# Hybrid decoder layer: the last head group's mask split between TensorE and DVE, the third tile taken up amid the casts of Wk, and retention's end reordered

**Trace summary.** How to read it: one execution, slowest core, us unless ns; L and a number is a source line. 1 busy time by engine, 2 the same in 40 slices (tenths; PEclk the granted TensorE clock), 3 DMA queues, 4 the chain that set the end, 5 groups by cost and what they waited for, 6 DMA issues and landing times.

```text
span 1465.6 us, 26303 instructions; the slowest of 8 cores (1457.6 to 1465.6 us)
## 1 busy us (share of the span) xinstructions
PE 1410.4 (96%) x7308; PEld 704.2 (48%) x7308; DVE 671.7 (46%) x1043; ACT 629.8 (43%) x2170; POOL 737.3 (50%) x753
## 2 busy tenths in 40 slices
PE   4999999999999899899999999999999999999998
PEld 1445554556665455444444444444444444444443
DVE  3646787565666677666323333302302302302554
ACT  4844444467777788677322222231031031033222
POOL 3747777767767677676312212363063063065454
PEclk9999999999999999999999999999999999999999
DMA  9994465936556988989951221779033033002444
GB/s 258 221 185 98 87 123 123 136 81 122 124 110 128 165 173 160 173 156 161 153 126 49 46 66 43 131 128 144 0 58 58 1 58 58 1 15 39 124 120 123
DMA packets 239485, 158.44 MB, mean 108 GB/s; under 512 B 159600, under 2 KB 217072, under 8 KB 239344
## 3 DMA queue, kind: packets, MB, share of 16 engines
q1 hardware_dynamic: 194800, 108.88, 32.3%
q0 software_dynamic: 44544, 47.88, 24.0%
HBM read 148.09 MB, written 19.14 MB: 114 GB/s over the span
## 4 chain that ended last, share of the span: by engine, by line
PE 84%; DMA 4%; DVE 3%; ACT 3%; issue 3%; POOL 2%; SPq 1%; ACTq 0%; DVEq 0%; POOLq 0%
PE pz L941 48%; PE ps L941 24%; PE pt L941 3%; DMA sb_qT<-sb_qkf 2%; PE po L941 2%; ACT sb_E L1463 1%; POOL sb_kf L1809 1%; DMA sb_wk<-w_in 1%; PE ps L1148 1%; PE po L1168 1%; DVE sb_qkf L1625 1%; ACT pz L1433 1%; DVE sb_tA L1612 1%; PE po L1169 1%; PE po L1010 0%
## 5 line engine op out<-in xcount | busy, mean ns | idle before, releaser
L941 PE MATMUL pz<-sb_wb,sb_hT_own 128*128 128x512 bf16 x1384 | 319.4, 379 | 2.4 <-ACT sb_v L1392 1.4
L1778 POOL TENSOR_TENSOR sb_aT<-sb_rl 128x512 bf16<-128x512 f32 x128 | 133.6, 1046 | 242.9 <-ACT sb_rl L1343 242.7
L941 PE MATMUL ps<-sb_wdn,sb_aT 128*128 128x512 bf16 x1024 | 223.6, 379 | 0.0
L941 PE MATMUL pz<-sb_actT,sb_wu 128*128 128x512 bf16 x1024 | 221.8, 379 | 0.9 <-ACT sb_rl L1343 0.9
L1343 ACT ACTIVATE sb_rl<-pz 128x512 f32<-128x512 f32 x128 | 76.4, 597 | 312.4 <-PE pz L941 308.3
L941 PEld LDWEIGHTS pz<-sb_wb,sb_hT_own 128*128 128x128 bf16 x1384 | 149.0, 111 | 128.2 <-issue 4.3
L1702 DVE TENSOR_TENSOR sb_x_t<-ps,sb_x_t 128x512 f32<-128x512 f32 x64 | 44.3, 692 | 264.1 <-PE ps L941 264.1
L941 PEld LDWEIGHTS pz<-sb_actT,sb_wu 128*128 128x128 bf16 x1024 | 100.1, 98 | 121.9 <-issue 1.3
L941 PEld LDWEIGHTS ps<-sb_wdn,sb_aT 128*128 128x128 bf16 x1024 | 100.2, 98 | 120.8
L1899 POOL TENSOR_TENSOR sb_qkf<-sb_tA,sb_tB 128x512 bf16<-128x512 f32 x69 | 98.1, 1422 | 74.6 <-DVE sb_tB L1614 71.5
L1463 ACT ACTIVATE sb_E<-ps,sb_rsK 128x128 bf16<-128x128 f32 x384 | 104.5, 383 | 40.8 <-PE ps L1148 40.8
(11 more groups left out here) (220 smaller groups left out, 2163.4 us busy)
## 6 DMA issues: line engine op xcount, KB each, us to landing
sb_tab<-atabs SPq DMA_DIRECT2D x69, 128.0 KB, 3.9
scr_att<-sb_ut SPq DMA_DIRECT2D x32, 264.0 KB, 3.2
sb_wb<-w_in POOLq DMA_DIRECT2D x8, 1024.0 KB, 22.1
sb_xt<-x_own SPq DMA_DIRECT2D x16, 512.0 KB, 3.9
sb_wu<-w_up POOLq DMA_DIRECT2D x8, 1024.0 KB, 15.2
sb_wdn<-w_down POOLq DMA_DIRECT2D x8, 1024.0 KB, 19.6
y<-sb_ot SPq DMA_DIRECT2D x15, 512.0 KB, 3.0
sb_wb<-w_in POOLq DMA_DIRECT2D x24, 256.0 KB, 5.0
```

The source lines that it names most:

```text
L941: ins = pe.matmul(out, l, r, start=(i == 0), stop=(i == n - 1))
L1778: pool.tensor_tensor(out=k.aT[:, j, tg * 512:(tg + 1) * 512], in0=k.rl1[u % 2][:], in1=k.rl1[u % 2][:], op=ALU.mult).then_inc(k.e_aT, 1)
```

**Timings so far.**

| what | value |
|---|---|
| time, median of 3 runs | 1467.12 us (1465.41 to 1613.96) |
| profiled execution: time; span of its slowest core | 1466.67 us; 1465.6 us |
| TensorE matmul busy | 1410.4 us (96% of the span) |
| DVE, ScalarE, GpSimd busy | 671.7, 629.8, 737.3 us (46%, 43%, 50%) |
| TensorE busy in 0 to 30 us | 9.87 of 30 us |
| TensorE busy in 230 to 330 us (retention's end, first attention steps) | 93.77 of 100 us |
| TensorE busy in 520 to 600 us (head group of dilation 4) | 73.71 of 80 us |
| TensorE busy in 600 to 700 us (last head group) | 93.87 of 100 us |

**Reference program.**

```python
def hybrid_layer(x, ...):                       # D = 1024, 4 x 4096 tokens
    h = rmsnorm(x, g_mix)
    z = h @ w_in                                # [1024, 9728]
    rq, rk, rv, rg, aq, ak, av, gl = split(z)
    # retention: 4 heads, dk 128, dv 256, chunks of 128 tokens
    y = retention_chunkwise(rotate(rq), rotate(rk) * 128 ** -0.5, rv)
    ret = (silu(rg) * rmsnorm(y)) @ w_ret_out
    # attention: 3 head groups of 4 heads of 128, (window, dilation) = (128,1), (512,4), (2048,16)
    for g, (window, dilation) in enumerate(ATT_PATTERNS):
        # per block of 128 queries (stride = dilation): its own and the previous block of 128 keys
        s = q @ k.T * 128 ** -0.5
        s = where((dist >= 0) & (dist <= w_sub) & (kpos >= 0), s, -inf)
        o_g, lse_g = softmax(s) @ v, log_sum_exp(s)
    att = sum(softmax(lse over g) * o_g) @ w_att_out
    x = x + (sig(gl_r) * ret + sig(gl_a) * att) @ w_o
    x = x + relu(rmsnorm(x) @ w_up) ** 2 @ w_down
    return x + sig(rmsnorm(x) @ w_pg) * (p @ w_pp)
```

**Patch.** In the last head group TensorE adds the mask for heads 0 and 1 alone. The mask of heads 2 and 3 is multiplied into `sb_E` by a DVE `mk` of 512 columns, which waits for all the exponentials of the step, and the second half of `U` waits for it. The planned time of `U` becomes s + 4.2 in all groups (it was 4.5, and 3.4 in the last). At the start the casts of Wk and the k projections of tiles 0 and 1 become events of their own (`wk_cast`, `k0`), and tile 2's normalisation and transposes stand among them. At retention's end `o` and the normalisation events of the last two tiles get later planned times, and `qk_tr` of the last tile stands 0.9 later.

```diff
         if T == NT2 - 1:
             p = b[T - 3]
             ...
+        elif T == 2:
+            ev += [(b[0] - 0.2, "x_sq", T), (b[0] - 0.1, "x_rs", T), (b[0] + 0.05, "x_sc", T)]
         else:
             ...
-            ev += [(h, "x_tr", T), (h + 0.6, "x_cp", T)] if T <= NT else [(n + (11.6 if late else 4.5), "x_dt", T)]
+        if T < NT2 - 1:
+            if T == 2:
+                h = b[0] + 0.25
+            if T == 0:
+                ev += [(b[0] + x, "wk_cast", c) for c, x in enumerate((-0.5, -0.4, -0.1, 0.1))]
+                ev += [(b[0] + 0.1 * c, "k0", c) for c in range(4)]
+            ev += [(h, "x_tr", T), (b[0] - 0.3 if T == 1 else h + 0.6, "x_cp", T)] if T <= NT else [(n + (11.6 if late else 4.5), "x_dt", T)]
...
-                ev += [(s + 12.3 + y, "qk_tr", T), (s + 13.0 + y, "qk_cp", T)]
+                y2 = y + (0.9 if T == NT2 - 1 else 0.0)
+                ev += [(s + 12.3 + y2, "qk_tr", T), (s + 13.0 + y2, "qk_cp", T)]
...
-                ev += [(f + 0.5, "s", T), (f + 1.7, "mt", T), (f + 6.4, "o", T), (s + 12.31, "exp_set", 0), (f + 0.4, "ones", 0),
-                       (18.0, "ut_zero", 0)]
+                ev += [(f + 0.5, "s", T), (f + 1.7, "mt", T), (f + 7.8, "o", T), (s + 12.31, "exp_set", 0), (f + 0.4, "ones", 0),
+                       (19.0, "ut_zero", 0)]
...
             if T == NT2 - 2:
-                dt = (0.3, 2.9, 3.0, 4.3, 4.4, 7.5, 8.1)
+                dt = (0.3, 2.9, 3.0, 4.3, 4.4, 8.0, 8.6)
             if T == NT2 - 1:
-                dt = (7.4, 10.0, 10.1, 12.8, 12.9, 16.6, 17.2)
+                dt = (8.6, 11.2, 11.3, 13.8, 13.9, 17.6, 18.2)
...
-                        ev += [(s, "S", q), (s + 0.5, "ex", q), (s + (4.5 if g else 3.4), "U", q), (s + (5.1 if g else 4.0), "ut", q)]
-                        if g:
-                            ev += [(s + 1.8, "mk", q)]
+                        ev += [(s, "S", q), (s + 0.5, "ex", q), (s + 4.2, "U", q), (s + 4.8, "ut", q), (s + 1.8, "mk", q)]
...
-                            ev += [(s - (14.0 if j == 0 else 7.5), "mg_in", j), (s + 4.5, "ob", j), (s + 7.6, "ob_st", j)]
+                            ev += [(s - (14.0 if j == 0 else 7.5), "mg_in", j), (s + 5.3, "ob", j), (s + 7.6, "ob_st", j)]
                             if 8 <= j < 12:
-                                ev += [(at + 1.75 + LAG_DT + 0.01, "oT_part", j - 8)]
+                                ev += [(e + LAG_DT + 0.01, "oT_part", j - 8)]
...
+        if what == "k0":
+            pe.wait_ge(k.w_ka, i + 1)
+            pe.wait_ge(k.w_kd, i + 1)
+            for U in range(2):
+                pe.wait_ge(*x_turned(k, U))
+                for c in (2 * i, 2 * i + 1):
+                    ins = pe.matmul((BK, BQ)[U][:], k.hT_pre[:, c, U * 128:(U + 1) * 128], k.Wk[:, c, :],
+                                    start=(c == 0), stop=(c == 7))
...
-                added = i >= 2 * NT
+                added = i >= 2 * NT and pr == 0
...
-                if i < 2 * NT:
+                if i < 2 * NT or pr == 1:
                     pe.wait_ge(k.b_P, i + 1)
                 else:
-                    pe.wait_ge(k.b_E, 2 * i + pr + 1)
+                    pe.wait_ge(k.b_E, 2 * i + 1)
...
+        if what == "wk_cast":
+            act.wait_ge(k.w_k32[i], 16)
+            act.copy(out=k.Wk[:, 2 * i, :], in_=k.wk32[:, 2 * i, :]).then_inc(k.w_ka, 1)
...
+        if what == "wk_cast":
+            dve.wait_ge(k.w_k32[i], 16)
+            dve.tensor_copy(out=k.Wk[:, 2 * i + 1, :], in_=k.wk32[:, 2 * i + 1, :]).then_inc(k.w_kd, 1)
...
         if what == "mk":
             dve.wait_ge(k.b_E, 2 * i + 2)
-            e = hv(k.E[i % 3][:], 4, 256)
-            dve.tensor_tensor(out=e, in0=e, in1=mask_of(k, i)[:].unsqueeze(1).to_broadcast([128, 4, 256]), op=ALU.mult).then_inc(k.b_P, 1)
+            h0 = 0 if i < 2 * NT else 2
+            e = hv(k.E[i % 3][:], 4, 256)[:, h0:4, :]
+            dve.tensor_tensor(out=e, in0=e, in1=mask_of(k, i)[:].unsqueeze(1).to_broadcast([128, 4 - h0, 256]), op=ALU.mult).then_inc(k.b_P, 1)
```

More of the change, by code:

```diff
@@ L1021, in pe_program @@
                     ins.then_inc(k.r_st, 1)
-        if what == "k":
[L1023 to L1035, removed]
+        if what == "k0":
[6 more added lines that the diff above has]
+                                    start=(c == 0), stop=(c == 7))
+                if i == 3:
+                    ins.then_inc(k.r_bk, 1)
+        if what == "k":
+            if T <= 1:
                 continue
@@ L1365, in act_program @@
                 dst = k.hT_own[:, :, t * 128:(t + 1) * 128]
-            if T == 1:
-                continue
             act.wait_ge(k.n_tr, T + 1)
[L1369 to L1376, removed]
+            act.copy(out=dst, in_=k.ptb[int(T == 1)].rearrange("p (c t) -> p c t", c=8)).then_inc(k.n_hT, 1)
+        if what == "wk_cast":
+            act.wait_ge(k.w_k32[i], 16)
+            act.copy(out=k.Wk[:, 2 * i, :], in_=k.wk32[:, 2 * i, :]).then_inc(k.w_ka, 1)
         if what == "kd" and T < NT:
```

**Outcome.** New time over old: 1.0159, so slower.

| | before | after |
|---|---|---|
| time, median | 1466.26 us (4 runs) | 1489.45 us (1487.45 to 1490.89, 4 runs) |
| ratio to before | | 1.0159, 95% interval 1.0145 to 1.0173 |
| slowest core of the profiled execution | 1465.6 us | 1486.4 us |
| TensorE matmul busy | 1410.4 us (96%) | 1402.1 us (94%) |

The account below looks back on a forecast made before the run. The prediction took TensorE to set the pace nearly throughout; 1467 + 7 (split mask) + 7 (moved U) - 2 (retention's end) - 1.5 (start) gave about 1477 us, range 1464 to 1486.

Parts of the forecast that it names:

- the start and retention's end: Start: tile 2 comes earlier, minus 1.5 us; retention's end: output product and q projection fill two TensorE waits, minus 2 us.
- the split mask: Last head group: added DVE multiply, some 0.35 us, and hand-over, about 0.1 us, in each of 16 steps, plus 7 us.
- the moved U: Dilation-4 group: U passes ahead of the k projection eight times, 14 us, perhaps half taken back by q waits, plus 7.
- The missing mask matmul: Last head group: removing the mask matmul of heads 2 and 3 shortens nothing on the path to the exponentials.
- full 4 us: Start's gain in the strongest way to no loss, with moved U nearly absorbed and DVE's multiply in slack, ending at 1464 us.

**Why the prediction was wrong.**

**The outcome.** The kernel became 23 us slower (1489.45 us, ratio 1.0159), where 11 us were forecast and at most 1486 us allowed. The direction and its two main mechanisms held; three terms of the sum and one that was left out did not. The main cause is that TensorE stands in front of U, the product of exponentials and v, because U now waits for a mask with no projection left to fill the time: in the last group for a new DVE multiply (put in alone: 9.7 us), and in the dilation-4 group because U was moved ahead of a k projection (moved alone: 7.3 us). Of the 12.8 us between the forecast sum (10.5 us more) and the result (23.3 us more), the start and retention's end together are 4.8 us, the split mask 2.7 us, the store 2.5 us and the moved U 0.3 us; 2.5 us are left, within what the intervals of the single runs allow.

**The moved U: right, with its size.** The prediction read from the planned times that U passes ahead of a projection in eight steps, at 1.7 us each (14 us) with half given back by waits for the transposed q, 7 us in all. With U moved alone, its eight waits for the mask totalled 13.3 us against 2.2 us before, the waits for q fell from 9.4 to 3.8 us, and the kernel took 7.3 us more (5.0 to 9.8 us by the interval). The added waiting was 11.1 us, less than the 14 us of the sum; that half of it came back had been a guess.

**The missing mask matmul buys nothing: right.** It belongs to heads 2 and 3, and the exponentials start with heads 0 and 1, 0.81 us into the step with and without it. With the mask split and U put behind a projection as well, so that U hardly waited (0.5 us), the kernel still took 1.9 us more (0.3 us less to 4.3 us more) than the kernel before.

**The split mask: mis-sized.** The term was 0.45 us in each of 16 steps, 7 us: a multiply of 0.35 us, as half of 0.69 us, and a hand-over of 0.1 us. The hand-over was right (0.10 us from the last exponential to the multiply), the multiply was not: its median in the 16 steps is 0.57 us on every core. Both together are 0.67 us, and the median core's step grew by 0.68 us (7.00 to 7.68 us), that of the slowest cores by 0.63 us, which is 10 us in 16 steps. The split alone measured 9.7 us; its interval, 6.5 to 12.8 us, would allow the 7 us, so it is the steps that show the miss. The multiply of half the columns is not half as long: it took 0.41 to 0.43 us in the 26 of the 128 steps (of eight cores) in which GpSimd had no arithmetic running at its start, and 0.43 us and more in the other 102, where GpSimd was multiplying the next step's table by the gains. In 101 of these the DVE multiply ended 0.28 to 0.30 us after GpSimd's instruction did. So by these traces most of the excess is a wait for GpSimd inside the instruction's own duration. The Trainium skill, "SBUF — State Buffer", section "Who interferes with whom", states that a DVE instruction with two SBUF inputs contends with a GpSimd instruction that reads SBUF, and that the one issued first holds the shared ports to its end. By that rule the multiply, with its exponentials and its mask both in SBUF, moves only when GpSimd is through, and the constant 0.28 to 0.30 us agrees. No run here took GpSimd's instruction away, so this part is read from the traces.

**The store in the DMA queue: left out.** The prediction gave the moved `U` a cost and overlooked that `ut`, moved with it, also places the store of the partial sum ahead of a q transpose in SyncE's program in 16 steps. Moved alone it cost 2.5 us (ratio 1.0017, 1.0008 to 1.0027): at the sixteenth attention step, one core of each kernel issued the transpose at the same time, and with the store ahead of it the score waited 2.37 us and started 1.4 us later.

**Retention's end and the start: wrong.** At retention's end an output product and a q projection were to fill two waits of TensorE, of 1.25 and 1.15 us, and give 2 us; at the start tile 2, taken up earlier, was to give 1.5 us. With these two parts alone the kernel took 1.3 us more (ratio 1.0009, 0.9998 to 1.0020). The step that failed is that a filled wait was counted as time won, without following the chain behind it. The two waits were indeed filled. TensorE's timeline at that place in the changed kernel, with the stretches between left out:

```profile
289.02 0.38 PE L953 MATMUL pt<-sb_ident,sb_qf 128*128 128x128 bf16 x4 [0.28 <-ACT sb_actT L1422]
...
292.05 0.38 PE L1092 MATMUL ps<-sb_qkT 128*128 128x128 bf16 x4 [0.69 <-ACT sb_qkT L1408]
...
296.47 3.65 PE L948 MATMUL pz<-sb_wb,sb_hT_own 128*128 128x512 bf16 x16 [0.49 <-ACT sb_vaug L1448]
...
302.05 3.65 PE L948 MATMUL pz<-sb_wb,sb_hT_pre 128*128 128x512 bf16 x15 [0.61 <-ACT pz L1432]
306.63 1.92 PE L948 MATMUL pz<-sb_wb,sb_hT_own 128*128 128x512 bf16 x8 [0.94 <-ACT pz L1432]
...
311.43 0.61 PE L953 MATMUL pt<-sb_ident,sb_rb 128*128 128x128 bf16 x8 [0.52 <-DVE sb_rb L1595]
```

The output product of the last but one tile starts 1.9 us earlier and that of the last 0.2 us later. TensorE now meets the chain of the other engines, four times at ScalarE and once at DVE: of these six waits the third was there before (0.51 us), and the other five sum to 3.0 us, against the 1.25 + 1.15 = 2.4 us that were attacked. At the start tile 2's k projection comes at 24.71 instead of 28.62 us, and the lead is lost at tile 3:

```profile
24.71 1.89 PE L948 MATMUL pz<-sb_wb,sb_hT_pre 128*128 128x512 bf16 x8 [2.31 <-DVE sb_rtB L1524]
...
25.91 3.23 DVE L1515 SCALAR_TENSOR_TENSOR sb_xnG<-sb_xt,sb_rs,sb_gmix_b 128x1024 bf16<-128x1024 f32 x1 [1.35 <-POOL sb_rs L1752]
...
29.40 0.84 PE L953 MATMUL pt<-sb_ident,sb_xnG 128*128 128x128 bf16 x8 [2.80 <-DVE sb_xnG L1515]
```

TensorE waits 2.31 us for the rotation and 2.80 us for tile 3's normalisation; at the sixth state product the median core is 0.3 us ahead (48.98 against 49.25 us). The prediction named both limits, rotations and tile 3, and still entered 1.5 us, a figure worked out from no row; nor does the one wait of 1.35 us that its row of the start shows support the "full 4 us" of its lower bound.

**What to carry to other kernels.**

A wait on TensorE is priced by what stands between the producer's start and the consumer in its list, so after an edit of planned times compare the order of every engine, the DMA queue's too: 0.3 us in a plan moved eight products and sixteen stores here. The mask work shifted from TensorE to DVE cost 9.7 us where its consumer waited for it, and gave nothing, either, where the consumer stood behind a projection: the next limit in the loop was close. A wait that was filled ahead of a chain of other engines was found again at that chain's next link.

**What the runs showed of the hardware that had not been expected.**

A wait on TensorE can cost more than its length. In the stretch from 460 to 470 us on the slowest core, before and after (the fields behind the busy times are the granted clock, the DMA share and GB/s):

```profile
460.00:470.00 10.00, 10.00 (x60) 5.52 (x58) 6.19 (x11) 7.17 (x36) 7.25 (x6) 1.00 0.82 146
```
```profile
460.00:470.00 10.00, 7.81 (x42) 4.01 (x41) 4.52 (x8) 6.04 (x31) 5.01 (x5) 0.83 0.68 114
```

In the changed kernel TensorE had stood 1.97 us for the transposed q, and then the granted clock was 0.83 over the stretch, that is, part of it at 1.2 instead of 2.4 GHz; the seven matmuls behind the wait took 2.98 us, where eight take 1.89 us at full clock. That is 1.7 us of full speed lost (0.17 of 10 us), on top of the wait. Behind the first 100 us the eight cores of the changed kernel have 16 such stretches, one of them twice as long, and those of the kernel before have 3; all 19 came with or right behind a wait of TensorE of 1.9 us or more, but 18 of the 34 waits that long in the changed kernel brought none. The loss is 3.0 us more per core than before, an estimate from these granted clocks: up to 3.0 of the 23.3 us, and a cost of long waits that the prediction had at nothing. With the store moved alone, in a profiled execution slower than its median (1474.65 against 1470.49 us), it was 2.4 us more per core, about as much as the store costs; with U moved alone 0.9 us. What makes the clock fall was not tried.

A group of steps can have two limits close together: with U put behind a projection, so that its wait for the mask was nearly gone, and a matmul less in every step, the last group was no faster than before, as the transposed q arrived 8.0 us too late in nine of its steps taken together.
